# Eight of sixteen gate tiles computed inside the chunked recurrence, its sums in other PSUM banks

## The edit

The preparation keeps gate tiles 0 to 7, one per step. Tiles 8 to 15 are computed in chunks 0 to 7 of the recurrence, one per chunk: its 16 products stand in nine places of the chunk, one or two at a time (`fill`). Their weights come in eight blocks of 128x128, each loaded again for the next tile when its last product has used it. The sums of the recurrence (rows, solution, outputs, next state) move out of banks 6 and 7 to the upper halves of banks 0 and 1, whose lower halves hold the `join` products; so `join` of levels 1 to 4 now also waits until the last of these sums has been read. `solved` moves behind the first `joined`, the first part of the outputs behind the second, and the copies and the state's addition move with them.

```diff
-            gate(2 * i + 1)
+            if i:
+                gate(i)
             pe.wait_ge(S("prep_rk"), i + 1)
...
-            if i + 1 < KT:
-                gate(2 * i + 2)
...
+        def fill(count):
+            for u in range(fills[0], min(fills[0] + count, 2 * KT * (N_GATE - EARLY))):
+                g, k, c = u // (2 * KT), u // 2 % KT, u % 2
+                if k == 0:
+                    pe.wait_ge(S("gate_taken"), EARLY + g)
+                if c == 0:
+                    pe.wait_ge(S(f"late_in{k}"), 16 * (g + 1))
+                mm = pe.matmul(PS[:, 6 + c, 0:CW], at(late_w[k], P), rhs_h(k, KEPT + c * CW, CW), start=(k == 0), stop=(k == KT - 1))
+                if c == 1:
+                    mm.then_inc(S("late_used"), 1)
+            fills[0] += count
...
+            if n and level < JOINS:
+                pe.wait_ge(S(("wk_we", "wk_ue", "wk_oe", "wk_ga")[level - 1]), n)
             per_head(0, 0, own, (lambda i, p0: head_at(W_AL[level % 2], i, other(i, p0)),
...
             join(n, 1)
+            fill(FILL[0])
+            joined(n, 1)
             if now:
                 solved(c)
-            joined(n, 1)
+            fill(FILL[1])
+            join(n, 2)
+            turn_v(n)
+            fill(FILL[2])
+            joined(n, 2)
             if now:
                 outputs_from_state(c)
-            join(n, 2)
-            turn_v(n)
-            joined(n, 2)
-            if now:
                 outputs(c)
+            fill(FILL[3])
             join(n, 3)
             scores_k(n)
+            fill(FILL[4])
             joined(n, 3)
             if now:
                 state_next(c)
+            fill(FILL[5])
             join(n, 4)
             turn_b(n)
+            fill(FILL[6])
             joined(n, 4)
             turn_k(n)
+            fill(FILL[7])
             join(n, 5)
             if n + 1 < NCH:
                 scores_b(n + 1)
+            fill(FILL[8])
             joined(n, 5)
...
# ScalarE, in each chunk
             join_take(n, 1)
             chunk_take(W_VT[n % 2], 4, 0, "wk_tv", n, "wk_ve")
+            if now:
+                outputs_take(c, "wk_o")
             join_take(n, 2)
             join_take(n, 3)
             chunk_take(W_BT[n % 2], 4, 1, "wk_tb", n, "wk_be")
-            if now:
-                outputs_take(c, "wk_ga")
...
             if n + 1 < NCH:
                 first_take(n + 1)
+                if EARLY + n < N_GATE:
+                    take_late(EARLY + n)
# VectorE, in each chunk
-            join_y(n, 4)
             if n:
                 dve.wait_ge(S("wk_gp"), n)
-                V.tensor_tensor(in_two(W_G), in_two(W_G), made_at(6, 1), ALU.add).then_inc(S("wk_ga"), 1)
+                V.tensor_tensor(in_two(W_G), in_two(W_G), made_at(0, 1), ALU.add).then_inc(S("wk_ga"), 1)
+            join_y(n, 4)
```

More of the change, by code:

```diff
@@ L2538, in build @@
     N_GATE = 2 * KT
+    EARLY = KT
     gate_st = [FREE + (3 + n) * T1 for n in range(4)]
+    LATE_ST = LO
+    FILL = (2, 2, 1, 2, 1, 2, 2, 2, 2)
+    assert sum(FILL) == 2 * KT
+    late_w = [SCM + k * P for k in range(6)] + [TMP + 8 * T1 + k * P for k in range(2)]
+    assert late_w[5] + P <= RING and late_w[7] + P <= TMP + 4608
     gate_w = [RING + st["lora_up"].slot0 * SLOT + (n + 1) * D for n in range(3)]
@@ L2566, in build @@
     over_heads = lambda ap, n: ap.unsqueeze(1).to_broadcast([P, n, CH])
+    sums_at = lambda c: (0, QW) if c < NCH - 1 else (6, 0)
     known_made = PS[:, 4:6, :].rearrange("p b (i t) -> p b i t", t=2 * CH)[:, :, :, CH:2 * CH]
@@ L2729, in _ @@
             gate_slab(g)
-        for g in range(N_GATE):
-            if g + 3 < N_GATE:
+        for g in range(EARLY):
+            if g + 3 < EARLY:
                 sp.wait_ge(S("gate_full"), g + 1)
@@ L2735, in _, with late_slab @@
             sp.dma_start(gate_dram[g], at(gate_st[g % 4], TW)).then_inc(S(f"gate_out{g % 4}"), 16)
+        def late_slab(g, k):
+            c0 = 2 * D + 3360 + g * P
+            sp.dma_start(at(late_w[k], P), w_in[k * P:k * P + P, c0:c0 + P]).then_inc(S(f"late_in{k}"), 16)
         sp.wait_ge(S("prep_done"), KT)
+        for k in range(KT):
+            late_slab(EARLY, k)
+        for g in range(EARLY, N_GATE):
+            if g + 1 < N_GATE:
+                for k in range(KT):
+                    sp.wait_ge(S("late_used"), KT * (g - EARLY) + k + 1)
+                    late_slab(g + 1, k)
+            sp.wait_ge(S("gate_taken"), g + 1)
+            sp.dma_start(gate_dram[g], at(LATE_ST, TW)).then_inc(S("late_out"), 16)
+        sp.wait_ge(S("late_out"), 16 * (N_GATE - EARLY))
         sp.dma_start(at(GUP[1], BW, 0, 32), I["g_up"][0][P:, 0:BW]).then_inc(S("g_up_in"), 16)
@@ L2749, in gates_back @@
                 for q in range(4):
-                    sp.wait_ge(S(f"gate_out{q}"), 16 * N_GATE // 4)
+                    sp.wait_ge(S(f"gate_out{q}"), 16 * EARLY // 4)
                 gates_half(0)
@@ L2923, in _ @@
             mm.then_inc(S("prep_bs"), 1)
-            if i + 1 < KT:
-                gate(2 * i + 2)
         pe.wait_ge(S("prep_done"), KT)
         pe.wait_ge(S("wk_g"), 1)
+        fills = [0]
+        def fill(count):
[9 more added lines that the diff above has]
+            fills[0] += count
         def per_head(bank, part, out, *terms):
@@ L2938, in per_head, with add_per_head @@
             return mm
-        def add_per_head(first, *terms):
+        def add_per_head(c, first, *terms):
+            bank, col0 = sums_at(c)
             for g in range(QH):
@@ L2944, in add_per_head @@
                         for p0 in (0, HD):
-                            mm = pe.matmul(PS[p0:p0 + HD, 6 + i // QH, g * CH:g * CH + CH], lhs(i, p0), rhs(i, p0),
+                            mm = pe.matmul(PS[p0:p0 + HD, bank + i // QH, col0 + g * CH:col0 + g * CH + CH], lhs(i, p0), rhs(i, p0),
                                            start=(first and g == 0 and j == 0), stop=not first, skip_group_check=True)
@@ L3012, in rows_from_values @@
                 pe.wait_ge(S("wk_ga"), c)
-            add_per_head(True, (lambda i, p0: score_at(W_MK[z], i, other(i, p0), 1),
+            if c == NCH - 1:
+                pe.wait_ge(S("gate_taken"), N_GATE)
+            add_per_head(c, True, (lambda i, p0: score_at(W_MK[z], i, other(i, p0), 1),
                                 lambda i, p0: head_at(W_VT[z], i, other(i, p0)))).then_inc(S("wk_wv"), 1)
@@ L3018, in rows_from_state @@
             pe.wait_ge(S("wk_wv"), c + 1)
-            add_per_head(False, (lambda i, p0: chunk_at(A_, c, i, p0), lambda i, p0: head_at(W_G, i, p0)))\
+            add_per_head(c, False, (lambda i, p0: chunk_at(A_, c, i, p0), lambda i, p0: head_at(W_G, i, p0)))\
                 .then_inc(S("wk_w"), 1)
@@ L3024, in solved @@
             pe.wait_ge(S("wk_xte"), JOINS * (c + 1))
-            per_head(6, 1, other, (lambda i, p0: head_at(W_XT[c % 2], i, p0), lambda i, p0: head_at(W_W, i, p0)))\
+            per_head(sums_at(c)[0], 1, other, (lambda i, p0: head_at(W_XT[c % 2], i, p0), lambda i, p0: head_at(W_W, i, p0)))\
                 .then_inc(S("wk_u"), 1)
@@ L3029, in outputs_from_state @@
             pe.wait_ge(S("wk_ue"), c + 1)
-            add_per_head(True, (lambda i, p0: head_at(W_G, i, p0), lambda i, p0: chunk_at(R_, c, i, p0))).then_inc(S("wk_os"), 1)
+            add_per_head(c, True, (lambda i, p0: head_at(W_G, i, p0), lambda i, p0: chunk_at(R_, c, i, p0))).then_inc(S("wk_os"), 1)
         def outputs(c):
@@ L3034, in outputs @@
             pe.wait_ge(S("wk_os"), c + 1)
-            add_per_head(False, (lambda i, p0: head_at(W_VT[z], i, other(i, p0)), lambda i, p0: score_at(W_MK[z], i, other(i, p0), 0)),
+            add_per_head(c, False, (lambda i, p0: head_at(W_VT[z], i, other(i, p0)), lambda i, p0: score_at(W_MK[z], i, other(i, p0), 0)),
                          (lambda i, p0: head_at(W_U, i, other(i, p0)), lambda i, p0: score_at(W_MB[z], i, other(i, p0), 0)))\
@@ L3042, in state_next @@
             pe.wait_ge(S("wk_be"), c + 1)
-            per_head(6, 1, own, (lambda i, p0: head_at(W_KT[z], i, other(i, p0)), lambda i, p0: head_at(W_VT[z], i, other(i, p0))),
+            per_head(0, 1, own, (lambda i, p0: head_at(W_KT[z], i, other(i, p0)), lambda i, p0: head_at(W_VT[z], i, other(i, p0))),
                      (lambda i, p0: head_at(W_BT[z], i, other(i, p0)), lambda i, p0: head_at(W_U, i, other(i, p0))))\
@@ L3277, in _ @@
             nc.scalar.activation(at(t_[7], T1), at(t_[7], T1), ACT.Sqrt).then_inc(S("prep_sq"), 1)
-            take_gate(2 * i + 1)
-            if i + 1 < KT:
-                take_gate(2 * i + 2)
+            if i:
+                take_gate(i)
         def chunk_take(dst, bank, part, ready, n, done):
@@ L3283, in chunk_take, with take_late @@
             nc.scalar.activation(in_two(dst), made_at(bank, part), ACT.Copy).then_inc(S(done), 1)
+        def take_late(g):
+            act.wait_ge(S("late_used"), KT * (g - EARLY + 1))
+            if g > EARLY:
```

(18 more changed lines are left out.)

## The program it belongs to

```python
p = h @ w_in[l]
y_conv = conformer_conv(p[..., :c_end], ...)
y_rwkv = rwkv7_time_mix(p[..., c_end:r_end], ...)
gates = jax.nn.sigmoid(p[..., r_end:] + b_gate[l])        # 528 tokens x 2048 columns
y = gates[..., :D_MODEL] * y_conv + gates[..., D_MODEL:] * y_rwkv
...
def step(s, inp):                                          # one token of the recurrence, 16 heads of 64
    r_t, w_t, k_t, v_t, a_t, b_t = inp
    sa = jnp.einsum("bhvk,bhk->bhv", s, a_t)
    s = s * w_t[:, :, None, :] + sa[..., None] * b_t[:, :, None, :] + v_t[..., None] * k_t[:, :, None, :]
```

## Baseline

| what | value |
|---|---|
| time, median of 3 runs | 4077.61 us (4076.87 to 4080.64) |
| profiled execution: time / span | 4074.46 us / 4072.7 us |
| PE / DVE / ACT busy over the span | 93% / 40% / 26% |
| 495 to 512 us (preparation): PE / DVE / ACT busy of 17.00 us | 17.00 / 13.66 / 8.83 us |
| 546 to 750 us (recurrence): PE / DVE / ACT busy of 204.00 us | 151.32 / 98.72 / 89.29 us |
| granted TensorE clock, share of full speed | 1.00 from 529 to 540 us, 0.61 from 540 to 546, 0.50 from 546 to 558, 0.97 from 558 to 564, 0.99 from 593 to 750 |

### Profiler output for the unedited kernel

One profiled execution on the slowest core, in us unless ns is written; L12 is line 12 of the kernel. 1 busy time (PEld: TensorE's weight loads), 2 busy tenths in 40 slices (PEclk: granted clock), 3 DMA queues, 4 the chain that ended last, 5 costly groups with the idle time before them and its releaser, 6 DMA issues. The chain is left out here.

```text
span 4072.7 us, 64249 instructions
## 1 busy us (share of the span) xinstructions
PE 3796.6 (93%) x27686; PEld 2536.1 (62%) x27686; DVE 1637.3 (40%) x2713; ACT 1050.2 (26%) x2220; POOL 805.7 (20%) x657
## 2 busy tenths in 40 slices
PE   8999977999999899989999799999989999979988
PEld 6777866787888666655555444444766688723322
DVE  2685864455453444356434300001444654411112
ACT  2212544312110314234211322111313441211111
POOL 2100012133540121213223111100312244300000
PEclk9999999999999899999999899999999999989999
DMA  3584300233233122010121599998220112399997
GB/s 116 192 295 166 93 19 5 90 121 98 83 91 86 54 72 70 27 42 21 62 79 69 219 394 415 412 412 339 64 91 27 42 63 104 124 375 427 427 427 305
DMA packets 196790, 673.56 MB, mean 165 GB/s; under 512 B 12174, under 2 KB 78414, under 8 KB 171678
## 3 DMA queue, kind: packets, MB, share of 16 engines
q1 hardware_dynamic: 190782, 649.53, 41.7%
q0 software_dynamic: 5728, 19.93, 1.6%
HBM read 647.38 MB, written 25.86 MB: 165 GB/s over the span
## 5 line engine op out<-in xcount | busy, mean ns | idle before, releaser
L563 PE MATMUL psum<-arena 128*128 128x256 f32 (+3 forms) x7120 | 1770.7, 410 | 14.3 <-DVE arena L631 6.5
L563 PEld LDWEIGHTS psum<-arena 128*128 128x128 f32 x7120 | 1348.6, 190 | 430.0 <-issue 11.2
L598 ACT ACTIVATE arena<-psum 128x256 f32<-128x256 f32 (+3 forms) x405 | 169.0, 417 | 922.6 <-PE psum L563 867.2
L1488 PE MATMUL psum<-arena 128*64 128x512 f32 x1536 | 345.2, 601 | 42.2 <-DMA arena<-in_w_e 39.2
L462 POOL TENSOR_TENSOR arena<-arena 128x512 f32<-128x512 f32 (+1 forms) x114 | 162.9, 1429 | 1006.4 <-PE psum L563 956.8
L1493 PE MATMUL psum<-arena 128*32 128x512 f32 x3072 | 347.6, 593 | 0.9 <-ACT arena L1855 0.7
L2443 DVE TENSOR_TENSOR arena<-arena,psum 128x512 f32<-128x512 f32 x32 | 22.0, 687 | 739.0 <-PE psum L1503 484.7
L1488 PEld LDWEIGHTS psum<-arena 128*64 128x64 f32 x1536 | 109.5, 138 | 264.5 <-issue 226.4
L390 PE MATMUL psum<-arena 128*128 128x265 f32 (+2 forms) x1120 | 252.7, 385 | 3.3 <-ACT arena L3198 3.3
L390 PEld LDWEIGHTS psum<-arena 128*128 128x128 f32 (+1 forms) x1120 | 208.3, 187 | 42.6 <-ACT arena L3198 3.7
L1493 PEld LDWEIGHTS psum<-arena 128*32 128x32 f32 x3072 | 98.5, 110 | 188.6 <-issue 172.0
(11 more groups left out here) (419 smaller groups left out, 4078.1 us busy)
## 6 DMA issues: line engine op xcount, KB each, us to landing
arena<-in_w_e SPq DMA_DIRECT2D x192, 2048.0 KB, 15.1
arena<-in_w_in SPq DMA_DIRECT2D x38, 2048.0 KB, 8.1
arena<-in_w_ada SPq DMA_DIRECT2D x24, 2048.0 KB, 11.6
arena<-in_ffn_up SPq DMA_DIRECT2D x22, 1024.0 KB, 7.6
arena<-in_w_branch SPq DMA_DIRECT2D x6, 2048.0 KB, 7.7
arena<-in_ffn_down SPq DMA_DIRECT2D x8, 1408.0 KB, 8.1
arena<-in_w_in SPq DMA_DIRECT2D x16, 512.0 KB, 4.4
arena<-in_w_out SPq DMA_DIRECT2D x4, 2048.0 KB, 7.9
```

The lines of the kernel that those rows point to most:

```text
L563: mm = pe.matmul(PS[:, bank, 0:cn], loaded, moved, start=fresh and k == 0, stop=k == h - 1, skip_group_check=not fresh)
L598: nc.scalar.activation(dst, PS[:, c if made == M5 else a, 0:cn], ACT.Copy, scale=scale).then_inc(S("sv_cp"), 1)
L1488: mm = pe.matmul(PS[c * HD:c * HD + HD, b + (m > 0), :], x(kk), w[:, k, c * BW:c * BW + BW], start=(kk == 0), stop=(kk == KT - 1))
```

## On the chip

The kernel needs nearly the same time, 0.5% more.

The change made the kernel slower: 4100.56 us (median of 5 runs, 4096.1 to 4102.19) against 4079.09 us (5 runs, 4076.87 to 4082.18) for the kernel before, a ratio of 1.005 with a 95% interval of 1.0035 to 1.0065. The forecast was 4088 us, in a range of 4067 to 4106. The profiled execution had a span of 4098.7 us, 26.0 more than the one of before.

A forecast was written before the change was run, and what follows sets the result against it. TensorE was taken to limit the preparation, a chain of levels across three engines the recurrence. 4077.6 less 12 us in the preparation plus 22 in the recurrence gave 4088 us, range 4067 to 4106.

The forecast's parts named there:

- The preparation: Preparation: TensorE limits a 17.10 us step; without one gate tile VectorE's chain sets 15.5 us, giving back 11 to 12 us.
- The step that failed: Recurrence: over half of some 6 us of delays per chunk falls into existing idle time, leaving 2.5 us, 20 over eight chunks.
- the sum: Whole kernel: 4077.6 - 12 + 22 = 4088 us, the 22 being 20 us over eight chunks plus 2 for the first.
- some 6 us of delays: Recurrence, per chunk: 3 us from fills delaying the next level, plus shared-bank waits of about 0.9, 1.0 and 0.9 us.
- 7.2 against 5.9 us: Recurrence: TensorE is idle 5.9 us per chunk, less than the 7.2 us of gate tile each chunk gets.
- The shared banks: Recurrence: `join` 1 waits for the rows' copy, 3 for the outputs' copy, 4 for the state's addition, about 0.9, 1.0, 0.9 us.
- The first chunk: Recurrence's first chunk, at half clock until 558 us: fills cost double there, 2 us more.
- The rival: Recurrence: issue stalls set the pace, fills only use them, under 0.5 us a chunk, 4070 us; chance of faster 0.24.

## Afterwards

### Why the prediction was right, and where it missed

The forecast was 4088 us, slightly slower; measured were 4100.56 us against 4079.09. The direction held, the size of the loss was about double, and the range of 4067 to 4106 us was wide enough for it.

The preparation. It was said that a step would fall from 17.1 to 15.5 us, since VectorE's chain would then set the pace, for 11 to 12 us in all and not the 57 us of TensorE time that eight gate tiles take. Measured: 15.22 us a step, 11.0 us in all. That the sum fits so closely is partly luck: seven steps were to gain 1.6 us each, six gained 1.9, and the first, at 15.11 us in both kernels, gained nothing. TensorE's granted clock fell to a mean of 0.83 there, with its pauses, and this cost little if anything: the steps at 15.22 us are close to the 15.11 us that the first step of the kernel before took, and VectorE was busy for 110.3 us of 122.4, as it was for 110.3 of 133.4 before. The Trainium skill ("TensorE: Matmul & The Clock Gate", "What's actually happening") has the clock at 1.2 or 2.4 GHz by how busy the array has lately been; by that rule, the trace agrees.

The recurrence. The main cause of the outcome is that each of eight chunks got one gate tile's 16 products (the fills) between its own small ones, and TensorE's idle time took in only about half of them. In chunks 2 to 8 its busy time rose by 8.0 us a chunk (16.1 to 24.1) and its idle time shrank by 3.8 (6.2 to 2.4), so a chunk grew from 22.27 to 26.44 us. With the gate products alone moved, in the old order and banks, the kernel was 19.1 us slower, the preparation's gain included. The second cause is the shared banks: with the new order and the shared banks but all gate products in the preparation a chunk took 23.01 us and the kernel was 10.2 us slower, while with the new order alone nothing changed (1.1 us, within its interval). The two costs alone make 29 us, measured were 21.5. Most of that difference is clock: with the gate products alone moved, four of seven chunks had a granted clock of 0.94 and took 27.5 us, the other three 25.6, some 8 us in sum, where all seven of the changed kernel had 1.00.

The step that failed is a term of the sum: that over half of some 6 us of delays would fall into idle time, leaving 2.5 us a chunk, 20 us in eight. It was 4.2 us in chunks 2 to 8 and 1.4 in the first, 30.6 us in all, where the sum had 22. Three things were wrong in it. First, a gate tile was costed at its time in an unbroken row of products, 7.2 us; cut into nine pieces between small products it occupied TensorE for 66.2 / 7 = 9.5 us (225 records in seven chunks, less overlapped than in a row). Second, the tile's time was held against the idle time, 7.2 against 5.9 us, and this comparison does not give the cost. Beside the kernel with order and banks but no gate products in the chunks (TensorE busy for 16.5 us and idle for 6.6 of 23.01), all products added 7.6 us of busy time and 3.4 to the chunk, half of them 5.0 and 2.5, and products of 16 columns, in the one chunk at full clock, 3.8 and 1.7. The half would have fitted into the idle time and still cost 2.5 us. In all three a chunk grew by 0.43 to 0.50 of the time added to TensorE. Third, a product in front of `joined` delays the chain, and this did not fall into idle time: with the first two products of a chunk moved from before the first `joined` to behind it, `joined` began 1.05 us earlier and a chunk was 0.73 us shorter. TensorE's wait of 0.8 us for the Sigmoid that frees the tile's two banks went away with that, but the same 0.8 us was then spent waiting for VectorE's addition.

The shared banks. Three waits of about 0.9, 1.0 and 0.9 us were forecast, for the rows' copy, the outputs' copy and the state's addition, in front of `join` of levels 1, 3 and 4. Without gate products in the chunks the trace has them at 0.8, 0.8 and 1.0 us, and a fourth that the forecast left out though the change makes it: 0.8 us for the solution's copy in front of `join` of level 2. Yet a chunk grew by only 0.74 us, because they replaced idle time on issue. With the gate products in place only the one for the rows is left (5.4 us in seven chunks). The stretch from the last chunk's start to the first reciprocal behind the recurrence was not in the sum at all: it is 52.9 us before, 57.3 with order and shared banks alone, 54.8 with the gate products alone, 58.8 with both. All four waits stand in the last chunk, 3.3 us together, and TensorE's idle time there rose from 5.6 to 8.9 us with order and banks alone. Its granted clock also fell, to 0.77 in the second half of that chunk (0.78 with both), where it was 1.00 before, and one idle time on issue of 2.8 us stands there (before, 3.0 us in four). How the 4.4 us divide among these is not shown. Why banks can't simply be shared is told by the Trainium skill ("PSUM — Partial Sum Buffer", "PSUM bank collisions raise a hardware error"): two engines must not touch one bank in the same partitions at once. No run here tried that; all show only what the waits cost.

The first chunk. At half clock fills were to cost double, 4.5 us there; it grew by 1.4 (19.25 to 20.65), with a granted clock of 0.84 instead of 0.63. This error took off some of the others.

The rival. It was said that the stalls on issue might set the pace, the fills would only use them, and the time would be 4070 us. Nothing bears out the first half: those stalls, 34.2 us in seven chunks, shrank to 9.9 with order and shared banks alone, and a chunk got longer by 0.74 us. The second half did not hold: with the gate products they shrank to 3.5 us, and a chunk grew by 4.2. What the stalls are isn't settled; the trace has one transfer of about 16 KB in the instruction queue per 3.8 us in these chunks, the spacing of the stalls, and as many still (40 in 161 us) where the stalls are mostly gone. No run isolated it.

Open as well is how a fill's cost divides between its columns and what comes with them. With 16 columns instead of 257 the one chunk at full clock took 24.67 us, in the middle between 23.01 without and 26.44 with fills, but in the others the clock fell, and the kernel was no faster.

### What to carry to other kernels

An engine's idle time in a stage is room for other work only in part, even where its sum is larger than the work: price the work as cut into pieces (here 9.5 us instead of 7.2), look at which pieces stand in front of a product that others wait for, and expect a share of it as a longer stage (here about half). Work taken from a stage gives back only the distance to the next limit there (1.9 us a step for 7.2 us of products). A bank that is shared to make room brings waits: list every one that the edit adds, and look for the stage in which nothing hides them.

### What the runs showed of the hardware

A pair of float32 products of 128x128 by 257 columns between 64x64 products occupied TensorE for 1.14 us (four records), with 16 columns still for 0.62 us at full clock. With such short fills the granted clock in chunks 2 to 8 was 0.87 on average, 0.77 in a stretch of about one chunk, where full fills in the same places had 1.00. Over the whole kernel it was 0.963 to 0.970 in all eight runs with short fills, 0.971 to 0.977 in the five with full ones. Cutting TensorE's work came with a slower clock, and the time was the same, 4098.27 against 4100.56 us. Full fills in the old order and banks had 0.96 in these chunks, so the length of the products is not all that decides it.

The idle times of TensorE on issue in the recurrence, often 1 us and more in the middle of a group of products and about 4 us apart, came to 4.9 us a chunk. With the new order alone it was 3.6, with the shared banks too 1.4, with the fills 0.5: they shrink wherever TensorE has to wait or work longer elsewhere, and the chunk does not get shorter by it. Instruction traffic of chunks 2 to 8 before, by queue:

```profile
q8 instruction: 41, 0.67, 1.8%
q14 instruction: 4, 0.03, 0.1%
```

41 transfers in 155.87 us are one per 3.8 us. TensorE's records there, 5182 matmuls and 5177 weight loads, are 253 per transfer.
